# Attention on TensorE: the next pair's scores behind the turns of a pair's second block, and long blocks' turned probabilities evicted per PSUM bank

## The diff under test

On TensorE, the scores of pair (n + 3) / 2 are issued behind the turns of an odd block n, ahead of its state step and values; before, they were issued ahead of the turns of block n + 1. Since EARLY holds all odd places of 8, this is so everywhere but at the start. The factors (turned inverses) are issued behind the state step. Blocks of tiles 4 to 7 are turned in two parts, four pieces in bank 4 and the rest in bank 5, each with its own semaphore count and its own wait for the eviction of that bank; ScalarE evicts them in two instructions. Blocks of tiles 0 to 3 use banks 4 and 5 in turn, as before. Each block now counts 2 in at_tr and at_pt. On VectorE, the maximum of block n + 2 comes first in step n, then the inverses, then the finish; the masks of the next pair of heads are made in steps 7 and 8 of a pair's 16 in place of 4 and 5.

```diff
--- before.py
+++ after.py
@@ -1680,7 +1680,8 @@
         ot_hi, ot_lo = sem("ot_hi"), sem("ot_lo")
         NA = N_HEADS * NT
         NQ = NA // 4
-        BIAS_AT = 5
+        BIAS_AT = (7, 8)
+        EARLY = (1, 3, 5, 7)
         TILE_ORDER = (0, 1, 4, 5, 2, 3, 6, 7)
         TURNED_AT = {6: 0, 4: 0, 2: 4 * S, 0: 4 * S}
 
@@ -1754,29 +1755,33 @@
                 dve.wait_ge(dve_chain, made)
             dve.wait_ge(at_s, n + 1)
             if n >= 3:
-                dve.wait_ge(at_tr, n - 2)
+                dve.wait_ge(at_tr, 2 * n - 4)
             b = 2 * (n % 2)
             nc.vector.tensor_tensor_reduce(out=scored(n)[:, 0:w],
                                            in0=ps[:, b:b + 2, :].rearrange("p a b -> p (a b)")[:, 0:w],
                                            in1=bias_of(h)[:, S - w:S], scale=-1.0, scalar=3e38, op0=ALU.add,
                                            op1=ALU.min, accum_out=nm_[:, n:n + 1]).then_inc(at_m, 1)
 
-        def turn_bank(n):
-
-            return 4 + n % 2 if block_of(n)[1] < 4 else 0
+        def turn_parts(n):
+
+            i = block_of(n)[1]
+            return [(4 + n % 2, 0, i + 1, 2)] if i < 4 else [(4, 0, 4, 1), (5, 4, i + 1, 1)]
 
         def att_pe(pe):
+            evicted = {4: 0, 5: 0}
+
             def transposes(n):
-                i = block_of(n)[1]
                 pe.wait_ge(at_e, n + 1)
-                if n:
-                    alone = turn_bank(n) and turn_bank(n - 1)
-                    if n > 1 or not alone:
-                        pe.wait_ge(at_pt, n - 1 if alone else n)
-                for k in range(i + 1):
-                    last = nc.tensor.transpose(ps[:, (turn_bank(n) or 4) + k // 4, (k % 4) * P:(k % 4 + 1) * P],
-                                               scored(n)[:, k * P:(k + 1) * P], ident[:, :])
-                last.then_inc(at_tr, 1)
+                done = 2 * n
+                for bank, k0, k1, count in turn_parts(n):
+                    if evicted[bank]:
+                        pe.wait_ge(at_pt, evicted[bank])
+                    for k in range(k0, k1):
+                        last = nc.tensor.transpose(ps[:, bank, (k - k0) * P:(k - k0 + 1) * P],
+                                                   scored(n)[:, k * P:(k + 1) * P], ident[:, :])
+                    last.then_inc(at_tr, count)
+                    done += count
+                    evicted[bank] = done
 
             def factors(q):
 
@@ -1799,7 +1804,7 @@
                 for i in range(part * n // 4, (part + 1) * n // 4):
                     k, a, b, first, last = steps[i]
                     if i == 0:
-                        pe.wait_ge(at_pt, 4 * q + 4)
+                        pe.wait_ge(at_pt, 8 * q + 8)
                     for r in range(2):
                         ins = nc.tensor.matmul(ps[64 * r:64 * r + 64, 6, a * P:b * P],
                                                V[:, k, (h + r) * HEAD_DIM:(h + r + 1) * HEAD_DIM],
@@ -1808,16 +1813,18 @@
                         ins.then_inc(at_pv, 1)
 
             for n in range(NA):
-                if n % 2 == 0 and n + 2 < NA:
+                if n % 2 == 0 and n + 2 < NA and (n == 0 or (n - 1) % NT not in EARLY):
                     scores_pair(pe, n // 2 + 1)
                 if n == 0:
                     pe.wait_ge(u_out, GT)
                 transposes(n)
-                if n % 4 == 0 and n:
-                    factors(n // 4 - 1)
+                if n % 2 and n + 3 < NA and n % NT in EARLY:
+                    scores_pair(pe, (n + 3) // 2)
                 if n == 0:
                     ssm_turn_pe(pe, 0, 0)
                 ssm_step_pe(pe, n)
+                if n % 4 == 0 and n:
+                    factors(n // 4 - 1)
                 if n >= 4:
                     values(n // 4 - 1, n % 4)
             factors(NQ - 1)
@@ -1826,14 +1833,14 @@
 
         def att_act(act):
             def rest(n):
-                i = block_of(n)[1]
-                act.wait_ge(at_tr, n + 1)
                 if n >= 8:
                     act.wait_ge(at_pv, n // 4 - 1)
-                w = (i + 1) * P
-                nc.scalar.activation(turned(n // 4, n % 2)[:, n // 2 % 2, 0:i + 1, :].rearrange("p a b -> p (a b)"),
-                                     ps[:, turn_bank(n), 0:w] if turn_bank(n) else
-                                     ps[:, 4:6, :].rearrange("p a b -> p (a b)")[:, 0:w], ACT.Copy).then_inc(at_pt, 1)
+                done = 2 * n
+                for bank, k0, k1, count in turn_parts(n):
+                    done += count
+                    act.wait_ge(at_tr, done)
+                    nc.scalar.activation(turned(n // 4, n % 2)[:, n // 2 % 2, k0:k1, :].rearrange("p a b -> p (a b)"),
+                                         ps[:, bank, 0:(k1 - k0) * P], ACT.Copy).then_inc(at_pt, count)
 
             link_act(act, nc.scalar.activation(small[:, 1:2], eps, ACT.Exp))
             act.wait_ge(u_out, GT)
@@ -1876,16 +1883,18 @@
 
             made = {}
             for n in range(NA):
+                if n + 2 < NA:
+                    maximum(dve, n + 2, made.get(block_of(n + 2)[0], 0))
+                if n % 4 == 0 and n:
+                    inverses(n // 4 - 1)
                 if n % 4 == 0 and n >= 8:
                     finish(n // 4 - 2)
-                if n % 4 == 0 and n:
-                    inverses(n // 4 - 1)
-                if n + 2 < NA:
-                    maximum(dve, n + 2, made.get(block_of(n + 2)[0], 0))
-                h, i = block_of(n + 2)
-                if i == BIAS_AT and h + 2 < N_HEADS:
-                    dve.wait_ge(at_m, n + 3)
-                    made[h + 2] = head_bias(dve, h + 2)
+                pair, r = divmod(n, 2 * NT)
+                if r in BIAS_AT and 2 * pair + 2 < N_HEADS:
+                    if pair:
+                        dve.wait_ge(at_m, 2 * NT * pair)
+                    h = 2 * pair + 2 + BIAS_AT.index(r)
+                    made[h] = head_bias(dve, h)
                 ssm_step_dve(dve, n)
                 ssm_rest_dve(dve, n)
             finish(NQ - 2)
```

## The computation

```python
def dilated_attention(q, k, v):
    ...
    for window, dilation in DILATED_BRANCHES:      # (128, 1), (512, 4), (2048, 16)
        o, l = dilated_window_branch(q, k, v, slopes, window, dilation)
        outs.append(o)
        lses.append(l)
    w = jax.nn.softmax(jnp.stack(lses, axis=-1), axis=-1)
    o = jnp.einsum('bshn,nbshe->bshe', w, jnp.stack(outs, axis=0))
    return o.reshape(B, S, ATTN_WIDTH)

def second_block(x, ...):
        ...
        q, k, v, u = jnp.split(proj, [ATTN_WIDTH, 2 * ATTN_WIDTH, 3 * ATTN_WIDTH], axis=-1)
        attn = dilated_attention(q, k, v).astype(x.dtype)
        ssm = s5_mixer(u, a_re[l], a_im[l], log_dt[l], b_re[l], b_im[l], c_re[l], c_im[l],
                       d_skip[l], w_glu[l], b_glu[l]).astype(x.dtype)
        mixed = jnp.concatenate([attn, ssm], axis=-1) @ w_mix_out[l]
        ...
```

## Where the time went without the edit

| what | us |
|---|---|
| median of 3 runs (lowest, highest) | 3159.32 (3157.42, 3162.17) |
| the profiled execution's own time | 3157.16 |
| its span | 3155.3 |
| busy: TensorE, VectorE, ScalarE, GpSimd | 3036.2, 1376.3, 869.7, 411.8 |
| attention: first score, last values | 2074.4, 2285.5 |
| TensorE busy in 2090 to 2290 | 178.93 |
| VectorE, ScalarE busy in 2090 to 2290 | 115.67, 123.96 |

### Profiler output for the unedited kernel

How to read it: one execution, slowest core, us unless ns; L and a number is a source line. 1 busy time by engine, 2 the same in 40 slices (tenths; PEclk the granted TensorE clock), 3 DMA queues, 4 the chain that set the end, 5 groups by cost and what they waited for, 6 DMA issues and landing times. The chain is left out here.

```text
span 3155.3 us, 36156 instructions
## 1 busy us (share of the span) xinstructions
PE 3036.2 (96%) x13904; PEld 2470.5 (78%) x13904; DVE 1376.3 (44%) x1715; ACT 869.7 (28%) x1313; POOL 411.8 (13%) x1004
## 2 busy tenths in 40 slices
PE   7999999999998989999999999999998999999998
PEld 5767888888886768888888877876677888888886
DVE  5653444444446353433343354335546333333336
ACT  6523211222113252111211133135644211121112
POOL 0001000000000000788870010011100000000000
PEclk9999999999999999999999999999999999999999
DMA  3112111111112022122221132212122111111113
GB/s 125 40 61 80 61 43 44 53 53 53 40 41 67 27 74 67 65 80 87 94 97 40 47 114 87 82 60 71 56 91 105 65 41 47 47 60 47 40 47 127
DMA packets 54405, 206.93 MB, mean 66 GB/s; under 512 B 7216, under 2 KB 7984, under 8 KB 52000
## 3 DMA queue, kind: packets, MB, share of 16 engines
q1 hardware_dynamic: 38592, 140.53, 13.3%
q0 software_dynamic: 15712, 65.02, 5.6%
HBM read 173.15 MB, written 31.20 MB: 65 GB/s over the span
## 5 line engine op out<-in xcount | busy, mean ns | idle before, releaser
L126 PE MATMUL ps<-region_a,region_b 128*128 128x512 f32 x1664 | 658.0, 395 | 18.1 <-DVE region_a L221 9.8
L128 PE MATMUL ps<-region_a,region_b 128*128 128x512 f32 x1664 | 649.9, 391 | 0.0
L127 PE MATMUL ps<-region_a,region_b 128*128 128x512 f32 x1664 | 649.8, 391 | 0.0
L815 DVE TENSOR_TENSOR acc<-acc,ps 128x1024 f32<-128x1024 f32 x288 | 350.9, 1219 | 332.2 <-PE ps L128 332.2
L126 PE MATMUL ps<-region_b,region_a 128*128 128x512 f32 x1088 | 432.6, 398 | 17.3 <-DVE region_b L121 10.0
L127 PE MATMUL ps<-region_b,region_a 128*128 128x512 f32 x1088 | 428.8, 394 | 0.0
L128 PE MATMUL ps<-region_b,region_a 128*128 128x512 f32 x1088 | 428.6, 394 | 0.0
L121 DVE TENSOR_TENSOR region_b<-raw,region_b 128x1024 fp32r<-128x1024 f32 x176 | 218.0, 1254 | 395.3 <-ACT region_b L117 395.1
L126 PEld LDWEIGHTS ps<-region_a,region_b 128*128 128x128 f32 x1664 | 314.2, 189 | 86.3 <-DVE region_b L121 7.3
L128 PEld LDWEIGHTS ps<-region_a,region_b 128*128 128x128 f32 x1664 | 313.7, 189 | 65.8
L127 PEld LDWEIGHTS ps<-region_a,region_b 128*128 128x128 f32 x1664 | 314.2, 189 | 64.8 <-issue 1.7
(11 more groups left out here) (290 smaller groups left out, 3204.5 us busy)
## 6 DMA issues: line engine op xcount, KB each, us to landing
raw<-stream SPq DMA_DIRECT2D x252, 512.0 KB, 3.3
ssm_row<-ssm_mid POOLq DMA_DIRECT2D x8, 1632.0 KB, 7.7
x_mid<-acc POOLq DMA_DIRECT2D x24, 512.0 KB, 3.0
ssm_mid<-made_osc POOLq DMA_DIRECT2D x8, 1024.0 KB, 4.3
ssm_mid<-made_out POOLq DMA_DIRECT2D x8, 608.0 KB, 3.3
acc<-x SPq DMA_DIRECT2D x8, 512.0 KB, 8.2
rold<-x POOLq DMA_DIRECT2D x16, 256.0 KB, 3.4
old_a<-x_mid POOLq DMA_DIRECT2D x8, 512.0 KB, 7.2
```

The source lines that it names most:

```text
L126: nc.tensor.matmul(psum, lhs(0), rhs(0), start=first, stop=False)
L127: nc.tensor.matmul(psum, lhs(0), rhs(1), start=False, stop=False)
L128: return nc.tensor.matmul(psum, lhs(1), rhs(0), start=False, stop=last)
L815: nc.vector.tensor_tensor(acc[:, t, :], acc[:, t, :], src, ALU.add).then_inc(F.sem["de"], 1)
```

## Expected

It took TensorE to set the attention stage's pace, with 17 us of waits to win. 5.5 + 3.2 + 2 won less 2.5 given back, about 8 us, took 3159.3 to 3151.3 us; it predicted 3151.5, range 3146 to 3158 us.

## Timing with the edit

Run time went up by 0.90%.

The changed kernel takes 3187.25 us (median of 4 runs, 3184.75 to 3190.38), the kernel before 3159.59 us in the runs beside it: 27.7 us more, a ratio of 1.0090 with a 95% interval of 1.0077 to 1.0102. It is slower. The profiled execution took 3189.59 us, with a span of 3187.8 us. The kernel before took 3159.6, 3158.1 and 3157.0 us beside the three groups of kernels told of here, so times of different groups are compared to within 1 to 3 us.

What follows compares the result with a forecast made beforehand.

Steps and rivals of the forecast that it cites:

- These 17 us are all that the change can win.: Attention stage: TensorE's waits of 7.0 us for evictions, 6.2 for maxima, 3.0 for inverses and 1.0 for others bound the gain.
- about 187 us between 2095 and 2288 us: The attention stage's stretch of the span, the only place the change acts, where TensorE was said to set the pace.
- Evictions, 7.0 us to about 1.5: TensorE's waits for ScalarE's evictions of turned blocks: one part per bank leaves about 1.5 of 7.0 us, 5.5 won.
- Maxima, 6.2 us to about 5.5 with the new waits: TensorE's scores waiting for VectorE's maxima: 3 of 6.2 us stay, 3.2 won, with about 2.5 us of new waits.
- the new waits: About 2.5 us directly behind turns of second blocks, where scores now stand ahead of the state work and values.
- Inverses, 3.0 us to about 1: TensorE's waits for inverses: factors come after the state step, so 3.0 us fall to about 1, 2 won.
- the forecast gain: Whole kernel: 5.5 + 3.2 + 2 us won, 2.5 given back, so about 8 us faster.
- The strongest way to a loss: Scores wait for maxima at 31 pairs, nothing behind allowed to run: 0.5 us each, 15 us, about 3164 us.
- The chance of 0.08: The whole kernel's predicted chance of being slower, against 0.57 for faster by over 0.2% and 0.35 for within 0.2%.

## Afterwards

### Why the prediction was wrong

The main cause of the 27.7 us is the place of the moved scores on TensorE: ahead of the state model's step. With the state step put ahead of the scores and nothing else altered, the changed kernel took 3160.5 us in place of 3187.25, against 3158.1 us for the kernel before beside it, a ratio of 1.0008 (0.9998 to 1.0017). TensorE's waits in the stage were 17.4 us before, 32.5 us in the changed kernel and 18.8 us with the state step first; its busy time was 176.4, 190.5 and 177.2 us, with a mean granted clock of 0.99, 0.95 and 0.99.

It acts at two places of each 8 blocks, with like weight:

- Behind the blocks with n % 8 = 3 the scores delay the state model's second product. VectorE takes its instructions in order and has the work on that product ahead of the next maximum and the finish of earlier values, so both come late. With the state step first at these blocks alone, TensorE's waits for maxima fell from 16.3 to 12.2 us, those of the factors from 14.0 to 7.6, and the kernel took 3170.7 us.
- Behind the blocks with n % 8 = 5 the scores wait for a maximum, and 1.05 us of state products that TensorE could make meanwhile stand behind them. With the state step first at these blocks alone, the factors' waits stayed at 14.0 us, but the waits for maxima fell from 16.3 to 9.1, the mean granted clock rose from 0.95 to 0.99, and the kernel took 3171.5 us.

Point by point:

- **"These 17 us are all that the change can win."** Not contradicted: no variant was faster than before. It said nothing of the loss, which has no such bound. (The stretch of "about 187 us between 2095 and 2288 us" is 193 us long; nothing hangs on it.)
- **Evictions, 7.0 us to about 1.5.** Right in size, 1.0 us in the changed kernel, but in part by luck: the prediction gave the whole fall to one part per bank, and with the eviction in two parts alone 3.8 us stayed. With the scores back at their old place and the rest of the change kept it was 1.0 us too, so the rest of the fall came with VectorE's order, the masks' or the factors' place; which of them is open. Nor is it a gain in time: with the eviction in two parts alone, waits for maxima rose from 6.2 to 7.9 us, and the time was 1.0010 of before (1.0000 to 1.0020).
- **Maxima, 6.2 us to about 5.5 with the new waits.** This step failed: 16.3 us. It held VectorE's own time of arrival fixed and didn't ask who waits for the work that the scores now stand in front of. That was VectorE, which sat idle 24.6 us for the second state product (5.0 before), and at one such place then ran product, maximum, inverses, finish, sum, scan and maximum in one unbroken chain of 5.8 us. It did name the work that would no longer fill TensorE's wait, but at 2.5 us in all it was sized too low: putting that work back ahead of the scores at the blocks with n % 8 = 5 alone took 7.2 us off.
- **Inverses, 3.0 us to about 1.** This step failed with the opposite sign: 14.0 us, of which 10.6 are for the finish, which the factors also need, which the change puts last on VectorE, and which the prediction left out. The late state step is the smaller part of it: with the state step first 11.7 us stayed, 9.5 of them for the finish. In the two kernels with VectorE's old order the factors waited for the inverses alone. With the scores at their old place and VectorE's new order the wait for the finish was 19.9 us, and the kernel took 3171.1 us. This step alone would have undone the forecast gain: with the state step first the factors' 8.7 us more outweigh the 7.3 us less for evictions and maxima. Whether the finish ahead of the maximum, with the state step first, would bring that gain was not run.
- **The clock wasn't in the sum.** The prediction priced waits only. Four times in the stage the granted clock went to half behind two waits close together, about 9 us by the mean clock of 0.95 against 0.99. With the state step first, it was 1.00 from 2100 to 2285 us. About 5 us of the added busy time aren't placed.
- **The strongest way to a loss** was named as scores meeting their wait for maxima with nothing behind them allowed to run, at 15 us of new waits and 3164 us. That is one part of what was seen: it is what happens behind the blocks with n % 8 = 5. VectorE's late start on the second product and the clock aren't in it, and meeting the wait early is not enough by itself: with the state step first the scores still meet it ahead of factors and values, and it is 4.9 us. The chance of 0.08 was too low for a change whose gain rests on an order between three in-order engines.

### What to carry to other kernels

When work on one engine is moved forward, ask not only what it waits for but who waits for what it now stands in front of: an in-order consumer whose next urgent instruction is behind that wait carries the delay into a chain that has nothing to do with it. Ask too whether the work now behind could have filled the moved work's own wait. Both say the same here: 1 us of state step ahead of 1 to 2 us of scores cost nothing that could be measured against the kernel before, and the other way round it cost 27 us. An order on one engine fits an order on another: VectorE's new order, with the places of masks and factors that go with it, helped by 13.5 us with the scores moved, and with the scores at their old place the kernel that had it was 13 us behind the kernel before; so such parts have to be tried together as well as alone.

### What the runs showed of the hardware

The clock fell without any long gap. At one place of the changed kernel, near 2215 us, TensorE waited 1.38 and 1.96 us with 0.95 us of small products between, was busy 2.66 of 6 us, and the granted clock was then 0.55 and 0.60 for the next two stretches of 2 us, in which eight small products took 1.89 us for 1.05. The Trainium skill (TensorE: Matmul & The Clock Gate, Part 1: The HAM clock gate) has the two levels of 1.2 and 2.4 GHz; means of 0.50 and 1.00 over 2 or 5 us in these traces are in keeping with it.

Such waits don't decide it by themselves. The same two waits of 1.38 and 1.96 us stood before each of three falls, and with the larger halved to 0.98 us (the state step first behind the blocks with n % 8 = 5) the clock stayed at 1.00 from 2110 to 2295 us. But with the state step first behind the blocks with n % 8 = 3 alone, waits of 0.64 and 1.96 us were followed by a fall near 2160 us and by none near 2211 and 2262 us. With the scores at their old place, a single wait of 1.71 us was followed by a fall near 2131 and 2233 us and by none near 2182 us. Short waits are to be counted as a risk to the clock, and not as a sure fall.
